# Three blocks joined, two more homes for own weight slabs, and memory turned on the chip

**Profile.** The page is one execution under the profiler, slowest core; times in us unless marked ns, Lnnn a source line. Parts: engine busy times, 40 slices in busy tenths (PEclk is TensorE's granted clock), DMA queues, the critical chain, the costliest instruction groups (busy, mean ns, idle before and its releaser), DMA issues. The chain is left out here.

```text
span 766.5 us, 11231 instructions; the slowest of 8 cores (759.4 to 766.5 us)
## 1 busy us (share of the span) xinstructions
PE 703.0 (92%) x4794; PEld 570.4 (74%) x4794; DVE 451.5 (59%) x623; ACT 315.3 (41%) x374; POOL 82.8 (11%) x123
## 2 busy tenths in 40 slices
PE   8999999989999999999999999999999897259775
PEld 8998878789899999888888888888899574123221
DVE  4585787685777857665455455355656113875444
ACT  5445666334457764445454453434356111010000
POOL 1400006001000000000000000103120001514310
PEclk9999999999999999999999999999999998555555
DMA  8645655513424445568777886488774995599995
GB/s 275 216 171 170 216 171 196 182 56 111 122 98 121 137 130 165 171 208 241 230 271 239 271 279 225 170 292 248 255 232 162 330 346 199 185 327 345 348 342 214
DMA packets 24626, 166.08 MB, mean 217 GB/s; under 512 B 3197, under 2 KB 3749, under 8 KB 5120
## 3 DMA queue, kind: packets, MB, share of 16 engines
q1 hardware_dynamic: 18960, 129.09, 51.6%
q0 software_dynamic: 5600, 36.25, 14.0%
q10 hardware_dynamic: 16, 0.01, 0.0%
HBM read 165.20 MB, written 0.14 MB: 216 GB/s over the span
## 5 line engine op out<-in xcount | busy, mean ns | idle before, releaser
L158 DVE TENSOR_TENSOR wL<-ring,wH 128x2048 fp32r<-128x2048 f32 x86 | 197.1, 2291 | 160.9 <-ACT wH L150 160.7
L150 ACT ACTIVATE wH<-ring 128x2048 fp32r<-128x2048 f32 x85 | 162.7, 1914 | 175.3 <-PE psum L164 99.1
L162 PE MATMUL psum<-wH,inH 128*128 128x512 f32 (+1 forms) x384 | 147.4, 384 | 1.0 <-DVE wL L158 0.9
L164 PE MATMUL psum<-wH,inL 128*128 128x512 f32 (+1 forms) x384 | 144.6, 377 | 0.0
L163 PE MATMUL psum<-wL,inH 128*128 128x512 f32 (+1 forms) x384 | 144.5, 376 | 0.0
L162 PE MATMUL psum<-inH,wH 128*128 128x256 f32 x360 | 104.3, 290 | 2.8 <-DVE wL L158 1.9
L163 PE MATMUL psum<-inL,wH 128*128 128x256 f32 x360 | 102.5, 285 | 0.0
L164 PE MATMUL psum<-inH,wL 128*128 128x256 f32 x360 | 102.5, 285 | 0.0
L162 PEld LDWEIGHTS psum<-wH,inH 128*128 128x128 f32 x384 | 72.3, 188 | 18.2 <-DVE wL L158 5.0
L164 PEld LDWEIGHTS psum<-wH,inL 128*128 128x128 f32 x384 | 72.3, 188 | 13.5
L163 PEld LDWEIGHTS psum<-wL,inH 128*128 128x128 f32 x384 | 72.4, 188 | 12.3
(11 more groups left out here) (493 smaller groups left out, 1023.5 us busy)
## 6 DMA issues: line engine op xcount, KB each, us to landing
ring<-in_w_stream SPq DMA_DIRECT2D x87, 1024.0 KB, 5.9
own_ring<-in_w_own SPq DMA_DIRECT2D x12, 1024.0 KB, 11.2
ring<-in_w_own SPq DMA_DIRECT2D x4, 1024.0 KB, 15.2
own_late_h<-in_w_own SPq DMA_DIRECT2D x4, 1024.0 KB, 18.3
own_beside<-in_w_own SPq DMA_DIRECT2D x3, 1024.0 KB, 9.4
own_late_l<-in_w_own SPq DMA_DIRECT2D x3, 1024.0 KB, 12.9
w<-in_cmp_w POOLq DMA_DIRECT2D x2, 1024.0 KB, 13.8
x<-in_w_own SPq DMA_DIRECT2D x2, 1024.0 KB, 14.3
```

The source lines that it names most:

```text
L150: act.activation(wH[:, slot, :], ring[:, slot, :], ACT.Copy).then_inc(hi_ready, 1)
L158: dve.tensor_tensor(wL[:, slot, :], ring[:, slot, :], wH[:, slot, :].bitcast(F32), ALU.subtract).then_inc(split_ready, 1)
L162: pe.matmul(out_, lhs[0], rhs[0], start=start, stop=False)
L164: return pe.matmul(out_, lhs[1], rhs[0], start=False, stop=stop)
```

**Starting point.**

| what | before |
|---|---|
| median of three runs | 773.71 us |
| profiled execution, own time | 768.26 us |
| its span on the slowest core | 766.5 us |
| spans of the eight cores | 759.4 to 766.5 us |
| TensorE busy | 703.0 us (92%) |
| VectorE busy | 451.5 us (59%) |
| DMA, mean | 217 GB/s, 166.08 MB |

**Task.**

```python
h = h + cross_attn(rms_norm_2(h, norm_xattn[l]), rms_norm_2(mem, norm_mem[l]), xa_wq, xa_wk, xa_wv, xa_wo)
h = h + peer_ffn(rms_norm_2(h, norm_ffn[l]), peer_wq, peer_subkeys, peer_down, peer_up)
return rms_norm_2(h, norm_final)

def cross_attn(hn, memn, wq, wk, wv, wo):
    q, k, v = hn @ wq, memn @ wk, memn @ wv          # 4 heads of 256
    p = softmax(q * 256 ** -0.5 @ k.T)
    return (p @ v) @ wo

def peer_ffn(hn, wq, subkeys, down, up):
    q = hn @ wq                                      # 8 heads, 2 halves of 64
    s = q @ subkeys.T                                # top 16 of each half, then top 16 of the sums
    act = gelu(hn . down[experts]) * softmax(top scores)
    return sum(act * up[experts])
```

**Modification.**

1. Two own slabs (numbers 11 and 12, the third and fourth of WQ) get homes where `w1`, the compression weights of the mixer, lay; their loads wait for the matmuls that read `w1` last (`hid_done`). There are 20 first homes in place of 18. These two homes share their semaphores with two others.
2. `mem` is no longer loaded. TensorE turns `memT` with 16 transposes in four groups, and ScalarE and VectorE copy each group out of PSUM. The probabilities and `zT` then need no norm and no gain, and `zT` is copied in two halves by two engines; the WV projection begins after the first half.
3. The three blocks are one, and the fillers at the two borders are gone.

```diff
-OWN_RING = OWN_SHARED + 3
+OWN_BESIDE_END = OWN_SHARED + 3
+OWN_RING = OWN_BESIDE_END + 2
+OWN_SIGNAL = list(range(OWN_BESIDE_END)) + list(range(OWN_SHARED, OWN_SHARED + 2))
-OWN_SLOT = list(range(OWN_SHARED, OWN_RING)) + list(range(OWN_EARLY + 1)) + [0, 1] + list(range(OWN_EARLY + 1, OWN_SHARED))
+OWN_SLOT = (list(range(OWN_SHARED, OWN_BESIDE_END)) + list(range(OWN_EARLY + 1)) + [0, 1]
+            + list(range(OWN_BESIDE_END, OWN_RING)) + list(range(OWN_EARLY + 1, OWN_SHARED)))
...
+                elif slot >= OWN_BESIDE_END:
+                    sp.wait_ge(N_["hid_done"], 1)
...
+        own_slots.extend(nc.alloc_sbuf_tensor_at(f"own_at_w1_{i}", [P, SLAB], F32, offset=at_ff + (FT * T + i * SLAB) * 4)[:, :]
+                         for i in range(2))
...
-                feed_own(sp, range(11, 18))
-                for t in range(NT):
-                    sp.dma_start(mem[:, t, :], ins["mem"][0, t * P:(t + 1) * P, :]).then_inc(M_["landed"], 16)
-                feed_own(sp, range(18, 22))
+                feed_own(sp, range(OWN_EARLY + 6, OWN_FIRST + 4))
...
-        with nc.Block(no_gpsimd_drain=True) as block:
...
-                keep_warm(pe, 2, 1)
+                def turn_memory(n):
+
+                    t, k0 = divmod(4 * n, KD)
+                    for k in range(k0, k0 + 4):
+                        mm = pe.transpose(psum[:, 4 + n % 2, (k - k0) * P:(k - k0 + 1) * P], memT[:, k, t * P:(t + 1) * P],
+                                          ident[:, :])
+                    mm.then_inc(M_["turned"], 1)
+
                 att_norm.wait_ready(pe)
                 own_project(pe, S_WQ, own_hT, 0)
+                turn_memory(0)
                 pe.wait_ge(O_["rows_copied"], 1)
                 turn_rows(pe, xq, 2).then_inc(O_["rows_turned"], 1)
+                turn_memory(1)
...
-                keep_warm(pe, 1, 5)
+                pe.wait_ge(M_["ready"], 2 + 2)
+                turn_memory(2)
...
-                keep_warm(pe, 2, 1)
+                turn_memory(3)
+                keep_warm(pe, 1, 1)
                 pe.wait_ge(X_["qkT_ready"], 2)
...
-                pe.wait_ge(M_["landed"], 16 * (2 * NT + 1))
+                pe.wait_ge(M_["ready"], 2 + 4)
                 pe.wait_ge(A_["pT_ready"], NG + 2)
                 for k in range(KD):
...
-                mm.then_inc(A_["o_done"], 1)
-                keep_warm(pe, 3, 5)
-                pe.wait_ge(G_["cat_ready"], 3)
+                    if k % 4 == 3:
+                        mm.then_inc(A_["o_done"], 1)
+                keep_warm(pe, 2, 5)
                 for i in range(4):
+                    if i % 2 == 0:
+                        pe.wait_ge(G_["cat_ready"], 3 + i // 2)
                     slab = own_landed_wait(pe, S_WV + i)
...
+                act.wait_ge(M_["turned"], 1 + 1)
+                act.activation(mem[:, 0, 0:512], psum[:, 4, :], ACT.Copy).then_inc(M_["ready"], 1)
...
-                act.activation(xpT[:, 0, :], psum[:, 1, 0:P], ACT.Copy, scale=mem_ms[:, 0:1]).then_inc(A_["pT_ready"], 1)
+                act.activation(xpT[:, 0, :], psum[:, 1, 0:P], ACT.Copy).then_inc(A_["pT_ready"], 1)
+                act.wait_ge(A_["o_done"], 1 + 1)
+                act.activation(zT[:, 0:4, :].rearrange("p k q -> p (k q)"), psum[:, 2, :], ACT.Copy)\
+                   .then_inc(G_["cat_ready"], 1)
...
-                dve.wait_ge(A_["o_done"], 2)
-                dve.tensor_tensor(zT[:, :, :], halves(2).rearrange("p (k q) -> p k q", k=KD),
-                                  gains[:, 4, :].unsqueeze(2).to_broadcast([P, KD, P]), ALU.mult)\
-                   .then_inc(G_["cat_ready"], 1)
+                dve.wait_ge(A_["o_done"], 1 + 2)
+                dve.wait_ge(G_["cat_ready"], 2 + 1)
+                dve.tensor_copy(zT[:, 4:8, :].rearrange("p k q -> p (k q)"), psum[:, 3, :]).then_inc(G_["cat_ready"], 1)
...
-        with nc.Block(no_gpsimd_drain=True) as block:
...
-                keep_warm(pe, 2, 1)
                 ffn_norm.wait_ready(pe)
```

More of the change, by code:

```diff
@@ L67 @@
 OWN_SHARED = OWN_EARLY + 1 + RING + OWN_LATE
-OWN_RING = OWN_SHARED + 3
+OWN_BESIDE_END = OWN_SHARED + 3
+OWN_RING = OWN_BESIDE_END + 2
+OWN_SIGNAL = list(range(OWN_BESIDE_END)) + list(range(OWN_SHARED, OWN_SHARED + 2))
 OWN_BESIDE_FFN = [0, 3, 4, 5, 6, 7, 1, 2]
-OWN_SLOT = list(range(OWN_SHARED, OWN_RING)) + list(range(OWN_EARLY + 1)) + [0, 1] + list(range(OWN_EARLY + 1, OWN_SHARED))
+OWN_SLOT = (list(range(OWN_SHARED, OWN_BESIDE_END)) + list(range(OWN_EARLY + 1)) + [0, 1]
+            + list(range(OWN_BESIDE_END, OWN_RING)) + list(range(OWN_EARLY + 1, OWN_SHARED)))
+OWN_FIRST = len(OWN_SLOT)
 OWN_CYCLE = [2, 3, 4, 5, 0, 1] + list(range(OWN_EARLY + 1, OWN_SHARED))
@@ L73 @@
 OWN_TURN = [OWN_SLOT[:n + 1].count(OWN_SLOT[n]) for n in range(N_OWN)]
+OWN_LOADS = [[OWN_SIGNAL[m] for m in OWN_SLOT[:n + 1]].count(OWN_SIGNAL[OWN_SLOT[n]]) for n in range(N_OWN)]
 OWN_LAST_IN_SLOT = [max((m for m in range(n) if OWN_SLOT[m] == OWN_SLOT[n]), default=None) for n in range(N_OWN)]
@@ L238, in build @@
         x_scaled, root_spread = sem("x_scaled"), sem("root_spread")
-        own_landed = [sem(f"own_landed{i}") for i in range(OWN_RING)]
+        own_landed = [sem(f"own_landed{i}") for i in range(OWN_BESIDE_END)]
         first_landed = own_landed[0:2]
@@ L1134, in feed_own @@
                     sp.wait_ge(O_["selected"], 1)
-                sp.dma_start(own_slots[slot], ins["w_own"][n, :, :]).then_inc(own_landed[slot], 16)
+                sp.dma_start(own_slots[slot], ins["w_own"][n, :, :]).then_inc(own_landed[OWN_SIGNAL[slot]], 16)
         def own_landed_wait(pe, n):
             slot = OWN_SLOT[n]
-            pe.wait_ge(own_landed[slot], 16 * OWN_TURN[n] + (LANDED_BEFORE[slot] if slot < len(LANDED_BEFORE) else 0))
+            pe.wait_ge(own_landed[OWN_SIGNAL[slot]], 16 * OWN_LOADS[n] + (LANDED_BEFORE[slot] if slot < len(LANDED_BEFORE) else 0))
             return own_slots[slot]
@@ L1687, in _ @@
                 sp.wait_ge(norm_ready, NT * (last_norm.n + 1))
-                feed_own(sp, (8,))
+                feed_own(sp, (OWN_EARLY + 3,))
                 feed(sp, s_w2 + SL_V - 1 - RING)
-                feed_own(sp, (9, 10))
+                feed_own(sp, (OWN_EARLY + 4, OWN_EARLY + 5))
                 feed(sp, s_w2 + N_WIN2)
-                feed_own(sp, range(11, 18))
-                for t in range(NT):
-                    sp.dma_start(mem[:, t, :], ins["mem"][0, t * P:(t + 1) * P, :]).then_inc(M_["landed"], 16)
-                feed_own(sp, range(18, 22))
+                feed_own(sp, range(OWN_EARLY + 6, OWN_FIRST + 4))
             @block.gpsimd
@@ L1715, in _ @@
                 pool_chain.step(pool, pool.memset(blocks[:, :, :, NBLK:], 0.0))
-                pool.wait_ge(own_used, OWN_RING - OWN_SHARED)
+                pool.wait_ge(own_used, OWN_BESIDE_END - OWN_SHARED)
                 pool_chain.step(pool, pool.memset(gmask[:, :], 1.0))
@@ L2098, in _ @@
                 att_norm.mean(dve, 6, XD ** 0.5)
[L2099 to L2119, removed]
-        with nc.Block(no_gpsimd_drain=True) as block:
+            end_slabs(N_WIN2)
+            xa = ExitStack()
@@ new lines, in build @@
+            xq = sb("xq", [P, 256], ctx=xa)
+            xqT = sb("xqT", [P, 2, P], ctx=xa)
+            qk = sb("qk", [P, D], ctx=xa)
+            qkT = sb("qkT", [P, KD, P], ctx=xa)
+            xs = sb("xs", [P, T], ctx=xa)
+            xpT = sb("xpT", [P, NT, P], ctx=xa)
+            zT = sb("zT", [P, KD, P], ctx=xa)
+            xneg = sb("xneg", [P, 1], ctx=xa)
+            xden = sb("xden", [P, 1], ctx=xa)
+            xo_ = sb("xattn_out", [P, 256], ctx=xa)
+            oT = sb("oT", [P, 2, P], ctx=xa)
@@ L2121, in _ @@
+            X_ = {n: sem("xa_" + n) for n in ("qk_copied", "qk_turned", "qkT_ready")}
+            S_WQ, S_WK, S_WV, S_WO, S_PQ = (N_OWN_W2 + 4 * i for i in range(1, 6))
+            QK_BANKS = (1, 3)
+            ffn_norm = OwnNorm(5)
+            head = lambda v, h: v[:, h * TO:(h + 1) * TO]
             @block.sync
             def _(sp):
-                feed_own(sp, range(22, N_OWN))
+                feed_own(sp, range(OWN_FIRST + 4, N_OWN))
             @block.tensor
             def _(pe):
-                keep_warm(pe, 2, 1)
+                def turn_memory(n):
[4 more added lines that the diff above has]
+                    mm.then_inc(M_["turned"], 1)
@@ L2158, in _ @@
                 mm.then_inc(A_["t_done"], 1)
-                keep_warm(pe, 1, 4)
-                pe.wait_ge(M_["landed"], 16 * (2 * NT + 1))
+                keep_warm(pe, 1, 3)
+                pe.wait_ge(M_["ready"], 2 + 4)
                 pe.wait_ge(A_["pT_ready"], NG + 2)
@@ L2203, in _ @@
                    .then_inc(X_["qkT_ready"], 1)
+                act.wait_ge(M_["turned"], 1 + 3)
+                act.activation(mem[:, 1, 0:512], psum[:, 4, :], ACT.Copy).then_inc(M_["ready"], 1)
                 act.wait_ge(A_["max_ready"], NG + 1)
@@ L2218, in _ @@
```

(86 more changed lines are left out.)

**Estimate beforehand.** It took a serial chain between TensorE and two copying engines, ending in a wait for the last PQ slab, then the expert gathers' transfers, as bounds; 3.1 + 2.0 + 0.8 - 0.3 + 0.5 = 6.1 us gave 767.6 us, range 764.0 to 771.0.

**Effect.** The edit saved 0.89% of the run time.

The changed kernel took 765.91 us (median of four runs, 765.60 to 766.17), the kernel before 772.82 us (four runs, 771.35 to 774.08). The ratio is 0.9911, with a 95% interval of 0.9892 to 0.9930: 6.9 us, or 0.9%, faster. Later both were timed and profiled again on one chip, where the ratio was 0.9945 (0.9906 to 0.9983). In other executions of either kernel two or four cores have a mean granted clock near 0.912 and the time is 3 to 7 us above these two medians; the changed kernel's four executions of the first comparison had no such core, and whether those of the kernel before had is not recorded.

What follows compares the result with a forecast made beforehand.

Steps and rivals of the forecast that it cites:

- 3 MB less behind the hole: Transfers behind the cross attention's own slabs: queue shorter by 3 MB, about 9 us at 344 GB/s, more than TensorE's wait.
- 3.1 us for this wait: End of the cross attention: TensorE's 3.07 us idle for the last PQ slab goes whole, a gain of 3.1 us.
- 1.0 us for each of two borders: Block borders: 0.65 us of sequencer and 0.68 us of fillers before the next projection; 1.0 us gained each, 2.0 in all.
- 0.8 us for `zT`: Value projection: the 1.22 us of `zT` mostly covered by its first half, with one filler less; 0.8 us gained.
- 0.3 us against it for 16 transposes: TensorE's chain: 16 transposes, in gaps where it waits for copies or ran fillers, lengthen it by some 0.3 us.
- 0.5 us for a clock that holds longer: About where the wait for PQ is: the clock, which drops there, may hold a little longer; 0.5 us gained.
- a slower end: Whole kernel: chance 0.05 of slower, beside 0.87 faster and 0.08 within 0.3%.
- the gathers pass the gain on: Expert gathers after the cross attention: they fill the transfers to the end, so what their start gains, the end should gain.

**Why the kernel became faster, and where the prediction was right.**

The main cause of the gain is that the last weight slabs no longer come too late. In the kernel before they bound the stretch from the cross attention's input to the first pick of the expert layer, and a shorter chain of compute could not show. The kernel before waits on every core for its last slab of the expert query weights. With only the two new homes added, which fetch 2 MB in a hole of the transfers, the stretch fell from 42.8 to 46.5 us, different on each core, to 42.2 us on all: 1.7 us less in the mean of the cores (43.9 to 42.2), 4.3 us on the slowest core. Joining the blocks is the second part, in the mean the largest: put back into the changed kernel, the two borders cost 2.04 us; but alone in the kernel before, joining lengthened the stretch by 1.1 us (45.0 us in the mean), since the slabs still bound it. The third part, the memory turned on the chip and `zT` in two halves, is what is left, 42.23 - 2.04 - 39.17 = 1.02 us; no run has it alone, but the rows account for it: the values' projection starts 0.94 us sooner behind its feeding matmuls, and the copy of the probabilities ahead of them is 0.08 us shorter without the norm.

The parts depend on their order. With the blocks joined and the memory turned, but without the homes, the stretch was 40.0 to 40.8 us, so 3.5 of the 4.7 us were there before the homes came, as dropping the memory's 1 MB shortens the queue too. The homes are enough by themselves to end the wait, and they are needed for its last 0.9 to 1.6 us.

The stretch shortens by 4.7 us in the mean of the cores (43.9 to 39.2) and by 7.3 us on the core that was last; the measured gains, 6.9 us and, with the cores' clocks alike, 4.9 us, lie between. Which part of the 2 us between these two is the clocks of the first comparison's executions is open: those of the kernel before were not recorded core by core; its profiled execution, in which every core had 0.922 or more, took 768.26 us. In the first two profiles the mean end of the cores moved by only 0.8 us (762.2 to 761.4), as the changed kernel's execution entered the stretch 1.2 us later and took 2.7 us longer from the first picked expert set to the end; side by side on one chip it entered no later and took 0.4 us longer.

The prediction gave 767.6 us, 6.1 us less than its start; the time was 765.91 us, 6.9 us less than the kernel before beside it. That the two gains agree so well is in part luck: in the mean of the cores the terms were worth 1.7 us (forecast 3.1), 2.0 (2.0), 1.0 (0.5) and nothing (0.5), together 4.7 us. Point by point:

- It said that TensorE stands idle for the last slab and that 3 MB less behind the hole take the wait away whole. This holds: no wait is left. Counted from the start of the stretch, the last slab lands 7.2 to 9.6 us sooner on seven cores and 10.6 us on the slowest core of the kernel before, where about 9 us were named. From 606 to 632 us the transfers run at 345 to 348 GB/s on the eight cores of the kernel before, with a DMA share of 1.00 or 1.01, and at 331 to 344 GB/s in the changed kernel, with a share of 0.97 to 1.00; no core of the eight profiles carries more than 348 GB/s in this stretch. That it had little more to give is an estimate from these shares; by it, moving or dropping bytes was the way to an earlier last slab.
- It took 3.1 us for this wait. This is the step that was mis-sized: it was read on the slowest core of one execution. The other cores lost 0.6 to 2.1 us (42.8 to 44.3 us of stretch against 42.2), and in a second profile of the kernel before the cores at full clock lost 1.1 to 2.3. On the slowest core about 1.9 us of the wait were one late completion mark of the slab, which came when the transfers had all but stopped; without it and the 0.94 us of clock behind it that core would have had a stretch of some 43.6 us (an estimate: 46.49 - 1.94 - 0.94), like the others. The length of the queue, from which the forecast argued, was the smaller part of that wait.
- It took 1.0 us for each of two borders. Both measured 1.02 us: put back, they cost 2.04 (1.01 and 1.03 us by the rows).
- It took 0.8 us for `zT` and 0.3 us against it for 16 transposes. Together 1.0 us was gained, not 0.5: the values' projection starts 0.94 us sooner (0.38 in place of 1.32 us after its feeding matmuls), and the transposes, with the fillers that they replace gone, cost nothing: from the first projection to the turn of the probabilities it took 16.23 us in both kernels.
- It took 0.5 us for a clock that holds longer. On the core with the longest wait the granted clock fell from 1.00 to 0.50 at about 647.6 us, 1.5 us after the wait had ended, and from the copy of the expert queries to the first pick it took 3.53 us; on the other seven it took 2.59 us already, and after the change it takes 2.59 us on all. So it is 0.94 us on one core and nothing on the rest.
- It gave a slower end a chance of 0.05. The granted clock brought none: the fillers at the borders are gone, and in the changed kernel the clock is 1.00 from 606 to 640 us, with 24.8 us of TensorE's work in the 26 us from 606 to 632 us on core 6, where the kernel before had 23.4. It was not held by the transposes alone: with only the blocks joined, no fillers at the borders and no transposes, the clock was 1.00 from 606 to 632 us too, on the six cores that were not near 0.81 already.
- It said that the gathers pass the gain on. They do, nearly whole: side by side on one chip, the time from the first picked expert set to the end was 112.6 us after and 112.2 us before.

**What to carry to other kernels.**

Before shortening a chain of compute, look at what lands last beside it: a saving ahead of a late transfer turned into a longer wait for it here (the stretch grew by 1.1 us), and the same edit was worth its full length, 2.04 us, once the transfer was early. A queue of loads that land one behind the other (on core 6 of the kernel before the last 11 slabs give their first completion marks 2.7 to 3.4 us apart) can be shortened by moving its loads into a hole that the trace shows (86 GB/s from 570 to 586 us here), into memory that is already dead then, or by making on the chip what it would fetch again, in gaps in which the engine waited or only ran fillers. Read a wait for a transfer on all cores and in more than one execution; the slowest core of one profile showed the largest of them, not the typical one. And look at whether bytes still move while an engine waits for a transfer: where they do not (4 GB/s from 644 to 648 us here), a shorter queue is not what that part of the wait asks for, though an earlier start still covers it.

**What the runs showed that was not expected.**

- Where no transfer is waited for, the cores agree to 0.01 us over a chain of 39 us (39.17 or 39.18 us on twelve cores of two executions). The scatter of the kernel before, 42.8 to 46.5 us, was the wait and, on one core, the clock that fell behind it.
- Work at half the granted clock can stand behind a wait. With only the blocks joined, core 7 stood idle 1.46 us for its last slab (after 1.86 us for the one before), and the next operations ran at half clock (granted clock 0.52 from 644 to 646 us and 0.50 after it):

```profile
644.78 1.94 PE L1149 MATMUL psum<-own_late_h,own_hT 128*32 128x256 f32 x16 [1.46 <-DMA own_late_h<-in_w_own]
...
647.32 1.22 PE L1157 MATMUL psum<-ident,pq 128*128 128x128 f32 x4 [0.59 <-ACT pq L2390]
```

  That turn takes 0.71 us in the changed kernel, at a clock of 1.00, and the last slab's 16 matmuls, 1.94 us here, take 1.07 us behind the wait of the kernel before, where the clock is still 1.00: 1.7 and 1.8 times as long at half the granted clock. That the waits brought it down is not shown: on two other cores of this run they were 3.2 and 2.8 us in all, and the clock did not fall before the first pick.
- A border between two blocks is 0.65 us of idle TensorE sequencer, on the chain, at both borders and on all eight cores of the kernel before, of homes only and of the changed kernel with the borders put back; in the second profile of the kernel before it is 0.59 to 0.65 us. What fills this time is not shown by any run here.
- VectorE stalled for 1.4 and 1.0 us between operations of the expert choice on core 7 of the changed kernel, with nothing that the profile shows to wait for. From the first `MAX8` to the first weighted matmul most cores take 31.0 us, and three or four in each execution 31.7 to 35.1, before and after alike. In the 3.2 us around the two gaps the transfers of that core are gathered rows alone and no load of program code. No run here isolates the cause.

```profile
666.14 0.49 DVE L2512 MAX8 vals<-work 128x8 f32<-128x128 f32 x2 [1.36 <-DVE work L2511]
667.59 0.09 DVE L2513 MATCH_VALUE_LOAD idx_u<-vals,work 128x8 f32 x1 [0.96 <-DVE vals L2512]
```
